# Fewer rows in the causal transform, half blocks, later turns, quarters at both norms, and split up chunks inside the output product

**Profile.** One profiled execution on the slowest core, in us unless ns is written; L12 is line 12 of the kernel. 1 busy time (PEld: TensorE's weight loads), 2 busy tenths in 40 slices (PEclk: granted clock), 3 DMA queues, 4 the chain that ended last, 5 costly groups with the idle time before them and its releaser, 6 DMA issues.

```text
span 3242.5 us, 43468 instructions
## 1 busy us (share of the span) xinstructions
PE 3207.9 (99%) x17938; PEld 2735.3 (84%) x17938; DVE 2216.9 (68%) x3037; ACT 1553.4 (48%) x1971; POOL 13.7 (0%) x29
## 2 busy tenths in 40 slices
PE   9999999999999999999999999999999999999999
PEld 7998888888888888786789888888878788888887
DVE  6665555677577567766568998766677877865464
ACT  4554444555355455546544555455433344444353
POOL 0000000000000000000000000000000000000000
PEclk9999999999999999999999999999999999999999
DMA  7546665666656665653555666666656665556665
GB/s 241 160 151 206 203 221 182 210 193 190 193 188 190 194 188 182 197 168 104 175 157 172 211 210 196 181 185 222 185 183 207 194 206 182 180 184 195 191 186 169
DMA packets 175766, 610.70 MB, mean 188 GB/s; under 512 B 19137, under 2 KB 27489, under 8 KB 174672
## 3 DMA queue, kind: packets, MB, share of 16 engines
q1 hardware_dynamic: 173584, 599.93, 59.4%
q0 software_dynamic: 1984, 7.99, 0.8%
HBM read 597.36 MB, written 10.49 MB: 187 GB/s over the span
## 4 chain that ended last, share of the span: by engine, by line
PE 96%; DVE 2%; ACT 1%; issue 0%; DMA 0%; SPq 0%; DVEq 0%; ACTq 0%
PE PS L1146 24%; PE PS L1163 16%; PE PS L1165 16%; PE PS L1164 16%; PE PS L1143 13%; PE PS L1173 2%; PE PS L1174 2%; PE PS L1175 2%; PE PS L1361 1%; PE PS L1374 1%; PE PS L1243 0%; DVE LO L1684 0%; PE PS L1197 0%; PE PS L1276 0%; PE PS L1315 0%
## 5 line engine op out<-in xcount | busy, mean ns | idle before, releaser
L1684 DVE TENSOR_TENSOR LO<-RAW,HI 128x1024 fp32r<-128x1024 f32 (+1 forms) x1096 | 1325.7, 1218 | 728.6 <-ACT HI L1383 726.1
L1383 ACT ACTIVATE HI<-RAW 128x1024 fp32r<-128x1024 f32 (+1 forms) x1096 | 1149.2, 1054 | 1112.5 <-PE PS L1165 755.0
L1146 PE MATMUL PS<-XX,HI 128*128 128x512 f32 x3456 | 836.1, 392 | 0.0
L1146 PEld LDWEIGHTS PS<-XX,HI 128*128 128x128 f32 x3456 | 632.2, 188 | 121.0
L1163 PE MATMUL PS<-HI,FH 128*128 128x512 f32 x1760 | 693.0, 394 | 9.9 <-DVE FL L1684 8.2
L1165 PE MATMUL PS<-HI,FL 128*128 128x512 f32 x1760 | 686.6, 390 | 0.0
L1164 PE MATMUL PS<-LO,FH 128*128 128x512 f32 x1760 | 685.6, 390 | 0.0
L1143 PEld LDWEIGHTS PS<-XX,LO 128*128 128x128 f32 x3456 | 443.6, 191 | 16.9
L1143 PE MATMUL PS<-XX,LO 128*128 128x256 f32 x3456 | 450.6, 283 | 0.0
L1163 PEld LDWEIGHTS PS<-HI,FH 128*128 128x128 f32 x1760 | 331.0, 188 | 79.5 <-issue 10.7
L1165 PEld LDWEIGHTS PS<-HI,FL 128*128 128x128 f32 x1760 | 330.9, 188 | 69.9
(11 more groups left out here) (286 smaller groups left out, 2051.2 us busy)
## 6 DMA issues: line engine op xcount, KB each, us to landing
RAW<-in_peer_ut SPq DMA_DIRECT2D x256, 512.0 KB, 4.1
RAW<-in_peer_v SPq DMA_DIRECT2D x256, 512.0 KB, 4.1
RAW<-in_ffn_w_up SPq DMA_DIRECT2D x176, 512.0 KB, 4.2
RAW<-in_w_in SPq DMA_DIRECT2D x136, 512.0 KB, 4.2
RAW<-in_ffn_w_down SPq DMA_DIRECT2D x88, 512.0 KB, 4.2
RAW<-in_w_mix_out SPq DMA_DIRECT2D x32, 512.0 KB, 4.2
RAW<-in_w_in_2c SPq DMA_DIRECT2D x32, 512.0 KB, 3.7
RAW<-in_w_out SPq DMA_DIRECT2D x32, 512.0 KB, 4.1
```

The lines of the kernel that those rows point to most:

```text
L1146: m = e.matmul(o, hi[:, k, x], XX[:, 4 * u + k, :, :].rearrange("p h s -> p (h s)"), start=first and k == 0, stop=last and k == 3, skip_gr ...
L1383: return e.activation(dst, src, ACT.Copy) if scale is None else e.activation(dst, src, ACT.Copy, scale=scale)
L1684: return e.tensor_tensor(dst, src, hi.bitcast(F32), ALU.subtract)
```

**Old kernel.**

| what | before |
| --- | --- |
| time, median of 3 runs | 3244.52 us (3242.04 to 3244.78) |
| the profiled execution's own time | 3244.31 us |
| span of the profile | 3242.5 us |
| mean granted clock of TensorE | 0.996 |
| TensorE matmul busy | 3207.9 us, 99% |
| TensorE weight loads busy (beside the matmuls) | 2735.3 us, 84% |
| VectorE busy | 2216.9 us, 68% |
| ScalarE busy | 1553.4 us, 48% |
| mean busy share of the DMA engines | 0.6 (188 GB/s) |
| share of TensorE in the chain that ended last | 96% |

**Task.**

```python
def first_block(x, ...):
    u = rmsnorm(h, norm_mix_g)                    # first norm
    b_a, c_a, v_a, q, k, v, gl_a, gl_b = split(u @ w_in)
    y_a = (b_a * centred_dwconv3(c_a * v_a, conv_a_w)) @ w_out_a
    y_b = banded_window_attention(rope(q), rope(k), v, sink) @ w_o_attn
    h = h + (sigmoid(gl_a + b) * y_a + sigmoid(gl_b + b) * y_b) @ w_mix_out
    up = centred_dwconv3(rmsnorm(h, norm_ffn_g) @ ffn_w_up, ffn_conv_w) + ffn_conv_b
    a, gv = up[..., :D_FF], up[..., D_FF:]        # D_FF = 5632
    h = h + (silu(a) * gv) @ ffn_w_down
    return rmsnorm(h, norm_final_g)

def second_block(x, ...):
    proj = rms_norm(x, norm1_g) @ w_in + b_in
    # conv_group: gated, then a causal depthwise convolution with 31 taps, layer norm, silu
    mixed = concat([conv_group(proj[..., :2048]), swa_group(q, k, v)])
    x = x + mixed @ w_out
    return x + peer(rms_norm(x, norm2_g))         # the norm before peer

# peer: 8 heads choose 16 of 16384 experts each;
# y = sum over the chosen of gelu(xn . peer_u[e]) * gate * peer_v[e]
```

**Modification.**

- Transform: the two sets of 33 left-over rows stand in one product of 66 rows, in the weights and in the input; one multiplication and one inverse row set of 66 replace a multiplication, a sum and 33 rows.
- Half blocks: the last block of the FFN's last third (`q == 10`) is gated and split in two halves, and the down product waits for each half by itself. The last unit of two products signals when its first token tile is done, so that adding the first tile (and, at the very end, storing it) goes ahead of the second.
- Later turns: the turns of the norm before the second block (`s == 2`) multiply one step earlier than they transpose.
- Quarters: at the first norm ScalarE squares each quarter after its turn, and the scaled cosines come before the spread, which moves four steps on. At the norm before the experts only the first quarter is turned ahead of the product, the others between its units, and TensorE gets twelve filler matmuls ahead of the sum.
- Up chunks 0 and 2 are split block by block inside the output product before them, every two units, and no more all together behind its last unit.

```diff
     back = part("out").reshape(128, 3, 256)
-    back[:, 0], back[:, 1], back[0:33, 2] = lr / n, li / n, one / n
-    back[33, 2] = 1.0
+    back[:, 0], back[:, 1], back[0:33, 2], back[33:66, 2] = lr / n, li / n, one / n, one / n
+    back[66, 2] = 1.0
     return d.astype(np.float32)
...
         yield
+        if s == 2:
+            yield
         me = ("turn", s, g)
...
         emit(*me)
+        if s == 0:
+            emit("first_sq", g)
         yield
...
         yield
+        emit("first_cos")
+        yield from pause(4)
         spread("first_spread")
...
+    def centred_half(q, b):
+        emit("taps1", q, 1, b)
+        yield
+        emit("glu_half", q, b)
+        yield
+
     def rotations():
...
                     product(("f", q, i, b), 4)
-                evacuations.append(centred(q, i))
+                    if q == 10 and i:
+                        evacuations.append(centred_half(q, b))
+                if q < 10 or not i:
+                    evacuations.append(centred(q, i))
         for g in range(4):
...
-    emit("n2_sum")
-    emit("n2_mul", 0)
-    for q in range(4):
+    def turned_scaled(q):
         if q < 3:
...
         emit(*me)
+        yield
+
+    keep_busy(2)
+    emit("n2_sum")
+    emit("n2_mul", 0)
+    for _ in turned_scaled(0):
+        pass
+    for q in range(1, 4):
+        beside.append(turned_scaled(q))
...
+    def from_chip(c):
+        yield from pause(2)
+        for j in range(4):
+            emit("split_up", c, j)
+            yield from pause(2)
+
     def from_aside(c):
...
         for g in range(4):
-            if g == 3 and then in (3, 4):
-                beside.append(from_aside(then))
+            if g == 3 and then is not None:
+                beside.append((from_aside if then > 2 else from_chip)(then))
             product(("y", c, g), 8)
-            if g == 3 and then in (0, 2):
-                for j in range(4):
-                    emit("split_up", then, j)
             emit("y", c, g)
...
     lmu, lneg, lss, lv, ly = (SM[:, o:o + 2] for o in (16, 18, 20, 22, 26))
+    junk0 = STAGE[:].rearrange("p (t c) s -> p t (c s)", t=2)
     junk1 = GT[:]
...
     LAST_DOWN = ("dl", 2, 3)
+
+    HALVES = ("o2_last", 3), ("y", 7, 3)
+    s_half = {step: sem("s_half_" + step[0]) for step in HALVES}
...
                     w.wait_ge(s_dve, V("q2", 2))
-                    e.dma_start(PC[33:34, :], a["conv_b"]).then_inc(l_cb, 16)
+                    e.dma_start(PC[66:67, :], a["conv_b"]).then_inc(l_cb, 16)
             elif kind == "keys_in":
...
             elif kind in ("d", "dl"):
-                w.wait_ge(s_dve, V("glu", THIRDS[step[1]][0] + j))
+                q = THIRDS[step[1]][0] + j
+                w.wait_ge(s_dve, V("glu_half", q, k % 4 // 2) if q == 10 else V("glu", q))
             elif kind in ("h2", "q2"):
...
                         m = e.matmul(o, y, hi[:, k, :], start=False, stop=last and k == 1, skip_group_check=True)
+                    if t == 0 and last and step in HALVES:
+                        m.then_inc(s_half[step], 1)
                 m.then_inc(s_mm, 1)
...
                         w.wait_ge(s, v)
-                    for i in range(2):
-                        rows = 128 if r == 0 else 33
+                    for i in range(2 - r):
+                        rows = 66 if r else 128
                         c = 256 * r + rows * i
...
                         w.wait_ge(s, v)
-                    for i in range(2):
-                        rows = 128 if r == 0 else 33
+                    for i in range(2 - r):
+                        rows = 66 if r else 128
                         c = 256 * r + rows * i
...
                     w.wait_ge(s, v)
-                parts = ((PRI[:, 0, :], 128), (PRI[:, 1, :], 128), (PC[0:34, 256 * n:256 * n + 256], 34))
+                parts = ((PRI[:, 0, :], 128), (PRI[:, 1, :], 128), (PC[0:67, 256 * n:256 * n + 256], 67))
                 for t in range(2):
...
                     copy(XH[:, 4 * q:4 * q + 4, 128 * t:128 * t + 128], four(spare(step, t))).then_inc(s_act, 1)
-            elif kind == "first_sum":
-                for q in range(4):
-                    w.wait_ge(l_xq[q], 16)
-                for t in range(2):
-                    e.activation(STAGE[:, 8 * t:8 * t + 8, :].rearrange("p c s -> p (c s)"), RES[:, t, :], ACT.Square,
-                                 accum_out=SSQ[:, t, 0:1]).then_inc(s_act, 1)
-                w.wait_ge(s_dve, V("first_sum", k=3))
-                e.activation(y1, y1, ACT.Sqrt).then_inc(s_act, 1)
-            elif kind in ("ffn_sum", "n2_sum"):
+            elif kind == "first_sq":
+                g, = k
+                c = slice(512 * g, 512 * g + 512)
+                w.wait_ge(l_xq[g], 16)
+                for t in range(2):
+                    e.activation(junk0[:, t, c], RES[:, t, c], ACT.Square, accum_out=SSQ[:, t, g:g + 1]).then_inc(s_act, 1)
+            elif kind in ("first_sum", "ffn_sum", "n2_sum"):
                 w.wait_ge(s_dve, V(kind, k=3))
...
                 copy(blocks(FH, q - THIRDS[n][0]), GV[q % 2][:]).then_inc(s_act, 1)
+            elif kind == "glu_half":
+                q, b = k
+                w.wait_ge(s_mm, multiplied(FFN_ENDS[2]))
+                w.wait_ge(s_dve, V("glu_half", q, b, k=1))
+                copy(blocks(FH, q - THIRDS[2][0])[:, 2 * b:2 * b + 2], GV[q % 2][:, 2 * b:2 * b + 2]).then_inc(s_act, 1)
             elif kind == "dl":
...
                     w.wait_ge(s_dve, V("conv_mul", n - 1, k=5))
-                for r, rows in enumerate((128, 33)):
+                for r, (rows, width) in enumerate(((128, 512), (66, 256))):
                     w.wait_ge(s_pe, P(*step, k=r + 1))
-                    copy(WT[0:rows, 512 * r:512 * r + 512], spare(step, r)[0:rows, :]).then_inc(s_act, 1)
+                    copy(WT[0:rows, 512 * r:512 * r + width], spare(step, r)[0:rows, 0:width]).then_inc(s_act, 1)
             elif kind == "conv_out":
...
                                         ALU.mult).then_inc(s_dve, 1)
+            elif kind == "first_spread":
                 w.wait_ge(s_act, A("first_spread"))
...
                 w.wait_ge(s_pe, P("turn", 0, 3))
-                w.wait_ge(s_dve, V("first_spread"))
+                w.wait_ge(s_dve, V("first_cos"))
                 w.wait_ge(s_mm, multiplied(step))
...
                 elif a_ == 1:
-                    w.wait_ge(s_act, A("first_sum", k=2))
+                    w.wait_ge(s_act, A("first_sq", 3))
                 for r in range(2):
...
                     w.wait_ge(s_dve, V("res_scale", 3) if kind == "o2" else V("o2", g))
-                w.wait_ge(s_mm, multiplied(step))
-                for t in range(2):
+                for t in range(2):
+                    if t == 0 and step in HALVES:
+                        w.wait_ge(s_half[step], 1)
+                    else:
+                        w.wait_ge(s_mm, multiplied(step))
                     e.tensor_tensor(RES[:, t, c], banks(step)[t], RES[:, t, c], ALU.add).then_inc(s_dve, 1)
...
                 rest(blocks(FL, j), GV[q % 2][:], blocks(FH, j)).then_inc(s_dve, 1)
+            elif kind == "glu_half":
+                q, b = k
+                c = slice(2 * b, 2 * b + 2)
+                j = q - THIRDS[2][0]
+                d = GV[q % 2][:, c]
+                w.wait_ge(s_act, A("silu", q))
+                w.wait_ge(s_dve, V("taps1", q, 1, b))
+                e.tensor_tensor(d, d, AV[q % 2][:, c], ALU.mult).then_inc(s_dve, 1)
+                w.wait_ge(s_act, A("glu_half", q, b))
+                rest(blocks(FL, j)[:, c], d, blocks(FH, j)[:, c]).then_inc(s_dve, 1)
             elif kind == "gains":
...
                 u, v = UV
-                low, rest_ = (spare(("conv_in", n), r).rearrange("p (i c) -> p i c", i=2) for r in range(2))
+                low = spare(("conv_in", n)).rearrange("p (i c) -> p i c", i=2)
                 weights = [WT[:, 256 * i:256 * i + 256].unsqueeze(1).to_broadcast([128, 2, 256]) for i in range(2)]
...
                 w.wait_ge(s_pe, P("conv_in", n, k=2))
-                w.wait_ge(s_dve, V("conv_mul", n, k=4))
-                e.tensor_tensor(u[0:33], rest_[0:33], WT[0:33, 512:1024].rearrange("p (i c) -> p i c", i=2),
+                e.tensor_tensor(PC[0:66, 256 * n:256 * n + 256], spare(("conv_in", n), 1)[0:66, 0:256], WT[0:66, 512:768],
                                 ALU.mult).then_inc(s_dve, 1)
-                w.wait_ge(s_dve, V("conv_mul", n, k=5))
-                e.tensor_tensor(PC[0:33, 256 * n:256 * n + 256], u[0:33, 0, :], u[0:33, 1, :],
-                                ALU.add).then_inc(s_dve, 1)
             elif kind == "q2":
...
                 n = 512 if g < 2 else 256
```

More of the change, by code:

```diff
@@ L111 @@
     "turn_mul": (0, 0, 2), "turn": (2, 2, 2),
-    "first_sum": (0, 3, 6), "first_spread": (1, 3, 5),
+    "first_sq": (0, 2, 0), "first_sum": (0, 1, 6), "first_cos": (0, 0, 4), "first_spread": (1, 3, 1),
     "q": (0, 0, 8), "kv": (0, 2, 10),
@@ L118 @@
```

(17 more changed lines are left out.)

**Predicted.** TensorE bounds the kernel nearly everywhere, busy 3207.9 of 3242.5 us. Terms 4 + 2.5 + 1 + 5 + 5 + 0.5 = 18 us gave 3227 us, 8 times in 10 between 3219 and 3237 us.

**Effect.** Run time went down by 0.92%.

| | before | after |
| --- | --- | --- |
| time, median of 4 runs each | 3244.02 us (3242.04 to 3244.78) | 3214.11 us (3213.45 to 3214.89) |
| the profiled execution's own time | 3244.31 us | 3214.89 us |
| span of the profile | 3242.5 us | 3213.1 us |
| mean granted clock of TensorE | 0.996 | 0.998 |
| TensorE matmul busy | 3207.9 us | 3192.8 us |

The ratio is 0.9908, 95% interval 0.9896 to 0.9919: the kernel became 29.9 us faster. The forecast was 3227 us, 17.5 us faster, with 3219 us as the lower end of its range.

The account below looks back on a forecast made before the run.

Parts of the forecast that it names:

- the later turns: At the third norm, ahead of the second block: turning later gives about 0.5 us.
- the splits with the half blocks: Output product starts: waits for FL, 8.2 us in four; splits inside the product and half blocks should remove 5 us.
- the transforms: One of four weight and two of eight input matmuls go per column group: 5.6 us, of which 5 us counted.
- The start: First norm: squares by quarters in free ScalarE time and a later spread win 3.3 us idle, about 1 us clock.
- the norm ahead of the experts: Second norm: first wait shortened about half a microsecond, second removed by interleaved turns, clock kept by fillers; 2.5 us.
- the end: Last 6.5 us, of which 4.5 us lack matmuls: adding and storing by halves takes off 1 us.
- The fear that splits inside the product would hold up the weight splits: In-order queues of ScalarE and VectorE: shifted squares, splits and turns delay weight splits, starving TensorE; about 3252 us.
- the clock kept by the fillers: Second norm, at clocks of 0.74 and 0.87 before: twelve filler matmuls keep the clock, within the 2.5 us term.
- one way to end slower: Shifted squares, splits and turns hold up weight splits, TensorE starves in several places: about 3252 us; chance of slower 0.02.

**Why the prediction was right in direction and too small.**

The main cause of the 29.9 us is that TensorE, which is busy for 99% of the span, was given back time at seven places, as forecast: by the two profiles its idle time fell by 14 us and its matmul time by 15 us. The size was wrong because three terms of the sum were priced by part of what they cost: the later turns, the splits with the half blocks, and the transforms. The weights pass in the same order in both kernels, and by the starts of the same weight unit in both traces the stages gave 4.0 (start), 2.0 (half blocks), 5.8 (later turns), 8.2 (transforms), 0.8 (norm ahead of the experts), 7.5 (split up chunks) and 1.0 us (end). The forecast had 4, then 5 for half blocks and splits together, 0.5, 5, 2.5 and 1 us, 18 us in all. Three parts, each put alone into the kernel before, took 6.5 us (turns), 7.6 us (splits) and 6.4 us (transforms) off a time of 3244.33 us, 20.5 us of the whole. The start, the half blocks, the norm ahead of the experts and the end were not tested alone; what is said of them is read from the traces of the whole change.

1. **The later turns, forecast at 0.5 us, were the largest miss: 5.8 us.** This term was named without a row for it. The profile before had four waits of TensorE for the scaled quarter, 4.1 us in total. With the extra yield alone, in the kernel before, all four waits were gone and the stage was 5.75 us shorter. The sum by rows: 4.1 us of waits; the transposes behind each, 1.03 in place of 1.25 us, four times 0.22; and the last matmul ahead of each wait, which takes 0.39 us but otherwise overlaps the next, as matmuls start 0.23 us apart, so another 0.16 us four times: 4.1 + 0.9 + 0.6 = 5.6 us. (The last part is an estimate from these rows.)

2. **The splits and half blocks: 5 us forecast, 9.5 measured.** The waits were the right ones: of 8.2 us of waits for FL, the low part of the hidden block, the forecast counted on 5, and those of 2.0, 1.0 and 3.7 us went, 6.7 us; the fourth, 1.5 us, stands at the second block's output projection and stayed. Missing was the clock. After the wait of 3.74 us TensorE ran at a granted clock of 0.51, that is at 1.2 GHz but for a sliver, and the first unit took 5.22 us in place of 2.85. In one run of the kernel before with twelve idle-time matmuls in that same wait, which changed nothing about the splits, the clock stayed at 1.00 and the unit took 2.82 us: 2.4 us were the clock's alone. The remaining 0.4 us stand at the same waits, beyond their rows. The fear that splits inside the product would hold up the weight splits did not come true: with the splits alone no wait for FL was left at the two products, and the gain was 7.5 us.

3. **The transforms: 5 us forecast, 8.2 measured.** The removed matmuls were priced nearly right: weights 2.03 to 1.49 us and input 3.57 to 2.59 us in a column group, 1.5 us four times, 6 us. By unit starts they gave 6.3 us. Overlooked was the inverse product, the last step of the transform, which has as many matmuls as before. Its third operand grew from 34 to 67 rows, and it became faster, from 3.18 to 2.60 us. With that height alone changed in the kernel before, against zero weights, the four inverse products came 0.58 to 0.86 us earlier each, 2.9 us together. In the changed kernel the unit starts drop by 2.7 us there; 0.8 us of the stage went back in one later wait (6.3 + 2.7 - 0.8 = 8.2). The Trainium skill, "TensorEngine Tiling (Array Packing)", Tiling Modes, says that changing the tiling mode drains TensorE. The faster product at 67 rows between matmuls of 128 agrees with that rule, with 0.58 us for 12 records; that 34 rows are run in another mode is not shown by any run here.

4. **The norm ahead of the experts: 2.5 us forecast, 0.8 measured.** The forecast had a first wait shorter by half a microsecond, a second wait of 1.2 us removed by the interleaved turns, and the clock kept by the fillers. The first held: measured against the units ahead of it, the first transposes start 0.4 us earlier. The other two failed. The query product starts 3.3 us after the first transposes, against 7.6 us for four quarters, and so 4.8 us earlier in all. But a new wait of 2.0 us for the split of the first quarter, which the transposes of the other quarters used to cover, stands ahead of it, and its first three units take 2.2, 0.9 and 0.9 us longer: the other quarters' transposes, 0.9 us each by the unit starts, now stand between the units, and the clock fell to 0.68 in the first. That leaves 0.8 us. In one run of the changed kernel without the fillers that first unit took 5.69 in place of 5.17 us, at a clock of 0.61: 0.5 us is all they gave in this pair of traces, and the clock fell with them too.

5. **The start (4 us) and the end (1 us) came out at their numbers, the start in part by luck.** The forecast for the start was 3.3 us of idle time and 1 us of clock, with the squares in ScalarE time that was free before. With the squares by quarters TensorE has no idle time from 30 to 45 us, and its clock there is 1.00, against 0.81 in the second part of that stretch before; this gave 5.3 us. But not all of that ScalarE time was free: the squares of the first quarter, 1.3 us, stand ahead of the first weight split, TensorE waits 1.48 us for it in place of 0.21, and the first matmul on weights starts at 13.61 us. In both kernels with these squares it starts there, in the six without them between 11.74 and 12.23 us. Of this loss 1.3 us stayed, which brought the 5.3 us to the 4.0 forecast. Adding and storing by halves took 1.0 us off the end.

The prediction named one way to end slower: the shifted work would starve TensorE in several places. The 1.3 us at the first weight split are of that kind; beyond it no place outside these seven changed by more than half a microsecond for good.

**What to carry to other kernels.**

Where one engine is busy for nearly the whole span, price each of its waits in full: the idle row, the overlap that the matmul ahead of it loses, slower first instructions behind it, and, where the granted clock falls behind a wait, the matmuls at half rate; here a row of 3.7 us was worth 6.4 us. Give each wait in the list a place before summing, with counts (four waits, 4.1 us) as a check that none was left out. Where an engine arrives at a result just before the engine that makes it is done, emitting the consumer one step later can remove the wait; here that cost nothing that the trace shows and gave 5.75 us. Filling a wait with idle matmuls gave 2.4 us where a wait of 1.0 us was left behind them, and 0.5 us where waits of 1.3 and 2.0 us were. Work moved into another engine's free time needs its place in that engine's queue checked as well: 1.3 us of squares ahead of the first weight split delayed everything behind it.

**What was not expected of the hardware.**

An inverse product of 12 matmul records, four of them with a contraction of 34 rows between others of 128, took 3.18 us; with 67 rows in those four, and nothing else changed, it took 2.60 us: more rows, less time. Other heights were not tried.

Whether the clock falls behind a short wait differs from run to run: the same wait of 2.0 us was followed by two units in 5.54 us at 1.00 in one trace and in 7.16 us at 0.76 in another, whose instructions up to there are the same. Such differences (0.9 to 1.6 us here) are as large as the smaller parts of this change. For that reason the gain of a single part is read from the first unit that the part can touch.
